# The down projection of a decoder layer as seven block products instead of eight

## The diff under test

The down projection is computed in 32 sets (8 groups of inner features by 4 quarters of the output features), each of 7 block products of 24 matmuls: 224 products, 5376 matmuls, where there were 64 units of 96, 6144 matmuls. For this each group needs seven operands (three of the four blocks of squared activations and four sums of blocks), each as high and low. They are made set by set during the up projection, by ACT (relu, square, two high parts) and DVE (four sums, two low parts), stored to DRAM, and streamed back in transfers of 1.06 MB into a ring of eleven places. The weight blocks of the down projection are summed by DVE (4 of 7 products) and split by ACT (high) and DVE (low) product by product, as in the up projection; POOL has no work there any more. The products accumulate in PSUM in a chain that ACT copies out after the first, sixth and fifth product of a set, and DVE adds banks and copies to h. The scaling by the inverse mean square is taken out of the loop: h is multiplied by the mean square before the down projection and by its inverse at the end, in the last group. Some semaphores are merged, and the signs of some sums in the up projection are turned.

```diff
-DN_PAIRS = D // 512
-DN_UNITS = 2 * DN_PAIRS
+DN_Q = D // 512
+DN_SETS = E_GROUPS * DN_Q
+DN_PRODUCTS = 7 * DN_SETS
...
+OP_PLACES = (4, 5, 6, 7, 12, 13, 0, 1, 2, 14, 15)
+OP_RING = len(OP_PLACES)
...
+    op_in = [at(f"op{r}", [P, 2, 4, HC], F32R, R1 + 8320 * k) for r, k in enumerate(OP_PLACES)]
...
+    rb = at("rb", [P, 2, 4, HC], F32, ZS)
+    sb = at("sb", [P, 4, HC], F32, ZS + 8320)
...
+    oh = at("oh", [P, 7, HC], F32R, SM + 1312)
...
-    f_dram = nc.dram_tensor("ffn_scratch", [2 * UP_SETS, P, 2 * HC], F32, kind="Internal").ap()
+    f_dram = nc.dram_tensor("ffn_scratch", [E_GROUPS, 7, P, 2, 4, HC], F32, kind="Internal").ap()
...
+    def dn_place(n):
+
+        if n == 0:
+            return 0, FIRST
+        if n == DN_PRODUCTS - 1:
+            return DN_SETS - 1, THIRD
+        d, r = divmod(n - 1, 7)
+        return (d + 1, FIRST) if DN_AFTER_FIRST[r] is None else (d, DN_AFTER_FIRST[r])
...
-        def up_store(j, s):
-            sp.wait_ge(s_c11, j + 1)
-            sp.wait_ge(up_out, j * 5 + C21_OUT)
-            sp.dma_start(f_dram[bass.ds(j * 2, 2)].rearrange("m p c -> p m c"),
-                         stg[:, s % 2].rearrange("p n t c -> p n (t c)")).then_inc(s_fst[s % 2], 16)
+        def rows_out(it, s):
+
+            g, k = (it, s - 1) if s else (it + (-1), 3)
+            sp.wait_ge(s_ol, it * 8 + (2 * s - 1))
+            for part_, src in ((0, oh[:, 0:3, :].bitcast(F32)), (1, rb[:, (s - 1) % 2, 1:4, :])):
+                sp.dma_start(f_dram[bass.ds(g, 1), 0:3, :, part_, k, :].rearrange("g o p c -> p (g o) c"), src)\
+                    .then_inc(s_str[(s - 1) % 2], 16)
...
+        def operand_load(g, i):
+
+            o = 7 * g + i
+            if g:
+                sp.wait_ge(s_op[i], 16 * g)
+            sp.dma_start(op_in[o % OP_RING][:, :, :, :].bitcast(F32).rearrange("p s k c -> p (s k c)"),
+                         f_dram[g, DN_OPERAND[DN_USE[i]]].rearrange("p s k c -> p (s k c)"))\
+                .then_inc(s_op[i], 16)
...
+        def rectify_and_square(it, s):
+
+            rows4 = rb[:, (s - 1) % 2, :, :]
+            act.wait_ge(s_c11, it * 4 + s)
+            act.wait_ge(up_out, it * 20 + 5 * s)
+            act.activation(rows4, rows4, ACT.Relu).then_inc(s_sqr, 1)
+            act.wait_ge(s_sqr, it * 8 + (2 * s - 1))
+            act.activation(rows4, rows4, ACT.Square).then_inc(s_sqr, 1)
+
+        def rows_high(it, s):
+            act.wait_ge(s_sqr, it * 8 + 2 * s)
+            wait_from(act, s_str[s % 2], rows_after(it, s - 2))
+            act.activation(oh[:, 0:3, :], rb[:, (s - 1) % 2, 1:4, :], ACT.Copy).then_inc(s_oh, 1)
+
+        def sums_high(it, s):
+            act.wait_ge(s_sum, it * 16 + 4 * s)
+            wait_from(act, s_sts, it * 128 + 32 * (s - 1))
+            act.activation(oh[:, 3:7, :], sb[:, :, :], ACT.Copy).then_inc(s_oh, 1)
+
+        PREPARE = {0: rectify_and_square, 1: rows_high, 3: sums_high}
+
+        def prepare(it, i):
+
+            if isinstance(it, int) and it == 0 and i < 14:
+                if i - 9 in PREPARE:
+                    if i == 10:
+                        act.wait_ge(s_ssum, KD)
+                    PREPARE[i - 9](0, 1)
+            elif i % 7 in PREPARE:
+                PREPARE[i % 7](it, i // 7)
...
+        def dn_high(it, n):
+
+            d, pos = dn_place(n)
+            par = (N_E + UP_SETS + d) % 2
+            if pos == FIRST:
+                act.wait_ge(raw_in[par], it * 32 + landed(N_E + UP_SETS + d))
+            if pos in DN_SUMS:
+                act.wait_ge(ff_sum, it * 16 + (4 * UP_SETS + 4 * d + DN_SUMS[pos]))
+            act.activation(dring_hi[n % 4], dn_weights(d, pos), ACT.Copy).then_inc(ff_hi, 1)
...
+        def dn_slot(it, n):
+
+            d, pos = dn_place(n)
+            act.wait_ge(ff_done, it * 28 + (UP_PRODUCTS + n + 1))
+            chain_copy(it, d, pos)
+            if not (isinstance(it, int) and n + 4 >= DN_PRODUCTS):
...
-        def group(it, g2):
-
-            g = it * 2 + g2
-            static = isinstance(it, int)
-            for c in range(DN_UNITS):
-                v = g2 * DN_UNITS + c + 1
-                if static:
-                    if not (g == E_GROUPS - 1 and c == DN_UNITS - 1):
-                        split_high(2 * N_E + 2 * DN_UNITS * it + v, "tall")
-                else:
-                    split_high(2 * N_E + v, "tall", it, 2 * DN_UNITS)
...
-        pool.wait_ge(up_done, UP_PRODUCTS)
-        with pool.Fori(0, E_GROUPS) as it:
-            for v in range(DN_UNITS):
-                split_low(2 * N_E + v, "tall", it, DN_UNITS)
...
+        def operand_sums_a(it, s):
+
+            b = (s - 1) % 2
+            dve.wait_ge(s_sqr, it * 8 + 2 * s)
+            wait_from(dve, s_sts, it * 128 + 32 * (s - 1))
+            dve.tensor_tensor(sb[:, 0], rb[:, b, ROW_A21], rb[:, b, ROW_A22], ALU.add).then_inc(s_sum, 1)
+            dve.tensor_tensor(sb[:, 2], rb[:, b, ROW_A21], rb[:, b, ROW_A11], ALU.subtract).then_inc(s_sum, 1)
+
+        def operand_sums_b(it, s):
+
+            b = (s - 1) % 2
+            dve.wait_ge(s_sum, it * 16 + (4 * s - 3))
+            dve.tensor_tensor(sb[:, 1], rb[:, b, ROW_A11], sb[:, 0], ALU.subtract).then_inc(s_sum, 1)
+            dve.wait_ge(s_sum, it * 16 + (4 * s - 1))
+            dve.tensor_tensor(sb[:, 3], rb[:, b, ROW_A12], sb[:, 1], ALU.add).then_inc(s_sum, 1)
+            dve.wait_ge(s_oh, it * 8 + (2 * s - 1))
+            dve.wait_ge(s_sum, it * 16 + 4 * s)
+            dve.tensor_tensor(rb[:, b, 1:4, :].bitcast(F32R), rb[:, b, 1:4, :], oh[:, 0:3, :].bitcast(F32), ALU.subtract)\
+                .then_inc(s_ol, 1)
+
+        def sums_low(it, s):
+            dve.wait_ge(s_oh, it * 8 + 2 * s)
+            dve.tensor_tensor(sb[:, :, :].bitcast(F32R), sb[:, :, :], oh[:, 3:7, :].bitcast(F32), ALU.subtract).then_inc(s_ol, 1)
+
+        PREPARE = {1: operand_sums_a, 2: operand_sums_b, 4: sums_low}
+
+        def prepare(it, i):
+
+            if isinstance(it, int) and it == 0 and i < 14:
+                if i - 9 in PREPARE:
+                    PREPARE[i - 9](0, 1)
+            elif i % 7 in PREPARE:
+                PREPARE[i % 7](it, i // 7)
...
+        def dn_low(it, n):
+
+            d, pos = dn_place(n)
+            dve.wait_ge(ff_hi, it * 28 + (UP_PRODUCTS + n + 1))
+            dve.tensor_tensor(dring_lo[n % 4], dn_weights(d, pos), dring_hi[n % 4].bitcast(F32), ALU.subtract)\
+                .then_inc(ff_lo, 1)
+
+        def dn_sums(it, n):
+
+            d, pos = dn_place(n)
+            b11, b12, b21, b22 = (dn_block(d, kk, f) for kk in range(2) for f in range(2))
+            if pos == SECOND:
+                dve.wait_ge(raw_in[(N_E + UP_SETS + d) % 2], it * 32 + landed(N_E + UP_SETS + d))
+                dve.tensor_tensor(b12, b12, b22, ALU.subtract).then_inc(ff_sum, 1)
+            elif pos == SIXTH:
+                dve.wait_ge(ff_lo, it * 28 + (UP_PRODUCTS + dn_turn(d, FIRST) + 1))
+                dve.wait_ge(ff_sum, it * 16 + (4 * UP_SETS + 4 * d + T3))
+                dve.tensor_tensor(b11, b12, b11, ALU.subtract).then_inc(ff_sum, 1)
+            elif pos == FIFTH:
+                dve.wait_ge(ff_lo, it * 28 + (UP_PRODUCTS + dn_turn(d, SEVENTH) + 1))
+                dve.wait_ge(ff_sum, it * 16 + (4 * UP_SETS + 4 * d + T2))
+                dve.tensor_tensor(b12, b22, b11, ALU.add).then_inc(ff_sum, 1)
+            elif pos == FOURTH:
+                dve.wait_ge(ff_lo, it * 28 + (UP_PRODUCTS + dn_turn(d, SECOND) + 1))
+                dve.tensor_tensor(b21, b21, b11, ALU.add).then_inc(ff_sum, 1)
 
         def front():
...
-        def ffn_square(g, c):
-            dve.wait_ge(s_fin[c // 4], g * 16 + 16)
-            dve.scalar_tensor_tensor(out=craw[:, c, :, :], in0=craw[:, c, :, :], scalar=0.0, in1=craw[:, c, :, :],
-                                     op0=ALU.max, op1=ALU.mult).then_inc(s_rsq, 1)
-            dve.wait_ge(s_rsq, g * NJ + (c + 1))
-            dve.tensor_tensor(craw[:, c, :, :], craw[:, c, :, :], rvar[:, :, :], ALU.mult).then_inc(s_rq, 1)
-
-        def ffn_low(g, par, c):
-            dve.wait_ge(s_fh, g * NJ + (c + 1))
-            dve.tensor_tensor(fl[par][:, c, :, :], craw[:, c, :, :], fh[par][:, c, :, :].bitcast(F32),
-                              ALU.subtract).then_inc(s_fl, 1)
...
-        def group(it, g2):
-
-            g = it * 2 + g2
-            more = not (isinstance(it, int) and g == E_GROUPS - 1)
-            for c in range(DN_UNITS):
-                if more:
-                    ffn_square(g + 1, c)
-                u = 2 * N_E + c
-                for e in range(2):
-                    hm = h[:, 2 * c + e, :, :]
-                    dve.wait_ge(pe_halves, g * (2 * DN_UNITS) + (2 * u + 1 + e))
-                    dve.tensor_tensor(hm, PP[:, e, :, 0:HC], hm, ALU.add).then_inc(drained[e], 1)
-                if more:
-                    ffn_low(g + 1, (g2 + 1) % 2, c)
-            for e in range(2):
```

(180 more changed lines are left out.)

442 lines of the change are left out of this document (270 added, 172 removed).

## What the kernel has to compute

```python
def merge_and_ffn(h, ...):
    ...
    z = rms_norm(h, norm_ffn_g)                      # h: 520 tokens x 2048
    a = jnp.square(jax.nn.relu(z @ w_up))            # w_up: 2048 x 8192
    return h + a @ w_down                            # w_down: 8192 x 2048
# then y = rms_norm(h, norm_final_g)
```

## The kernel as it stood

| what | value |
|---|---|
| time, median of 3 runs | 2870.47 us (2868.2 to 2873.42) |
| span of the profiled execution | 2870.6 us |
| PE busy | 2799.1 us (98%), 22714 matmuls |
| DVE busy | 1409.6 us (49%) |
| ACT busy | 903.6 us (31%) |
| POOL busy | 859.6 us (30%) |
| DMA | 353.70 MB, mean 123 GB/s |

### One profiled run, no edit

How to read it: one execution, slowest core, us unless ns; L and a number is a source line. 1 busy time by engine, 2 the same in 40 slices (tenths; PEclk the granted TensorE clock), 3 DMA queues, 4 the chain that set the end, 5 groups by cost and what they waited for, 6 DMA issues and landing times.

```text
span 2870.6 us, 52925 instructions
## 1 busy us (share of the span) xinstructions
PE 2799.1 (98%) x22714; PEld 2728.3 (95%) x22714; DVE 1409.6 (49%) x2130; ACT 903.6 (31%) x1152; POOL 859.6 (30%) x280
## 2 busy tenths in 40 slices
PE   6999999999999999999989999999989999999998
PEld 6998999999999889999989999999989999999998
DVE  4666764653738023322277777777752222223222
ACT  4133223233222133323243434444332222222223
POOL 2443432332336423333300000000034444444441
PEclk9999999999999999999999999999999999999999
DMA  6233332322348434444424343443463233332321
GB/s 191 81 104 98 129 104 71 103 71 78 101 139 295 156 121 133 133 127 132 130 78 140 120 146 123 136 134 124 140 222 119 89 118 118 120 135 99 119 89 60
DMA packets 268621, 353.70 MB, mean 123 GB/s; under 512 B 9706, under 2 KB 199362, under 8 KB 267241
## 3 DMA queue, kind: packets, MB, share of 16 engines
q1 hardware_dynamic: 231955, 294.97, 31.0%
q10 hardware_dynamic: 29262, 30.28, 3.2%
q0 software_dynamic: 7200, 25.30, 2.6%
HBM read 309.51 MB, written 41.19 MB: 122 GB/s over the span
## 4 chain that ended last, share of the span: by engine, by line
PE 84%; issue 6%; DVE 4%; POOL 2%; ACT 2%; DMA 1%; DVEq 1%; ACTq 0%; POOLq 0%
PE PP L1933 55%; PE PP L2305 17%; PE AB L2305 3%; PE PP L1960 3%; POOL lo L1186 2%; PE AB L1945 1%; PE AB L2193 1%; PE AB L2139 1%; PE AB L2130 1%; DVE prod L1603 1%; DMA qb<-q_scratch 1%; PE AB L2021 0%; DVE lo L1702 0%; DVE craw L1827 0%; ACT AB L795 0%
## 5 line engine op out<-in xcount | busy, mean ns | idle before, releaser
L1186 POOL TENSOR_TENSOR lo<-raw,hi 128x2048 fp32r<-128x2048 f32 x168 | 799.0, 4756 | 1886.1 <-ACT hi L774 1210.1
L774 ACT ACTIVATE hi<-raw 128x2048 fp32r<-128x2048 f32 x168 | 321.3, 1913 | 612.1 <-PE PP L1933 594.0
L1933 PE MATMUL PP<-zh,hi 128*128 128x260 f32 x2080 | 439.1, 292 | 2.0 <-DVE dheld L1398 1.1
L1933 PE MATMUL PP<-fh,hi 128*128 128x260 f32 x2048 | 413.9, 283 | 7.3 <-issue 4.9
L1933 PE MATMUL PP<-zh,lo 128*128 128x260 f32 x2080 | 419.8, 283 | 0.0
L1933 PE MATMUL PP<-zl,hi 128*128 128x260 f32 x2080 | 419.5, 283 | 0.0
L1933 PE MATMUL PP<-fh,lo 128*128 128x260 f32 x2048 | 413.2, 284 | 0.0
L1933 PE MATMUL PP<-fl,hi 128*128 128x260 f32 x2048 | 412.5, 283 | 0.0
L1702 DVE TENSOR_TENSOR lo<-raw,hi 128x1024 fp32r<-128x1024 f32 x224 | 274.0, 1225 | 156.2 <-ACT hi L1042 154.9
L1933 PEld LDWEIGHTS PP<-zh,hi 128*128 128x128 f32 x2080 | 321.1, 189 | 20.6 <-issue 17.1
L1042 ACT ACTIVATE hi<-raw 128x1024 fp32r<-128x1024 f32 x224 | 236.7, 1060 | 280.8 <-DVE raw L1719 79.2
(11 more groups left out here) (429 smaller groups left out, 5309.0 us busy)
## 6 DMA issues: line engine op xcount, KB each, us to landing
raw<-in_w_in_dram SPq DMA_DIRECT2D x36, 2048.0 KB, 8.3
raw<-in_w_up_dram SPq DMA_DIRECT2D x32, 2048.0 KB, 9.4
raw<-in_w_down_dram SPq DMA_DIRECT2D x32, 2048.0 KB, 8.1
ffn_scratch<-stg SPq DMA_DIRECT2D x32, 520.0 KB, 2.8
craw<-ffn_scratch SPq DMA_DIRECT2D x16, 1040.0 KB, 6.3
raw<-in_w_out_dram SPq DMA_DIRECT2D x8, 2048.0 KB, 9.7
gates_scratch<-gst ACTq DMA_DIRECT2D x32, 260.0 KB, 3.3
raw<-in_w_attn_out_dram SPq DMA_DIRECT2D x8, 1024.0 KB, 5.4
```

The costliest lines, as they stand in the source:

```text
L774: act.activation(part(hi, kind, u), raw_unit(kind, u), ACT.Copy).then_inc(hi_done, 1)
L1186: pool.tensor_tensor(part(lo, kind, u), raw_unit(kind, u), part(hi, kind, u).bitcast(F32), ALU.subtract)\
L1933: mm = pe.matmul(PP[:, slot, f, 0:HC], w[:, k, P * e:P * e + P], a[:, f, :], start=(k == 0 and n == 0), stop=(k == nk - 1 and n == 2))
```

## Timing with the edit

New time over old: 1.0327, so slower.

The changed kernel took 2964.61 us (median of 4 runs, 2958.1 to 2968.15), the kernel before 2869.82 us (4 runs, 2868.2 to 2873.42). The ratio is 1.0327, with a 95% interval of 1.0314 to 1.034: 95 us slower, though it has 768 matmuls less. The 76 us gain that was forecast did not come.

What follows compares the result with a forecast made beforehand. PE was taken to bound both projections. Fewer matmuls 92, change of projections +4, up projection -6, first down sets -3, last group -9, tail -2: 76 us gained, so 2794 us, range 2775 to 2832.

Steps and rivals of the forecast that it cites:

- The saving: Down projection: 5376 matmuls instead of 6144, at 0.12 us each, take 92 us off the path if PE stays fed.
- its ends: Down projection: about 3 us lost in the first four sets (DVE scaling h), about 9 us in the last group.
- the change of projections: Between up and down projection: 7.3 us of idle PE mostly goes, as the operands are ready; 4 us back.
- the tail: End of the kernel: grows by 1 to 2 us, entered in the sum as 2 us lost.
- The steady down stage stays with PE: Steady down projection: PE sets the pace at 20.1 us a set, DVE needing 18.3 us and ACT half its time.
- share has room: DMA: carries about 200 GB/s instead of 157 and 108, with room left, so no loss was entered.
- A slip of 0 to 0.5 us in many of the 32 sets, 6 us in all: Up projection: 6 us lost, with DVE's work rising from 15.2 to 19.1 of 20.1 us a set.
- waits on ACT: Up projection: DVE waits for ACT, which gets some 4.3 us of its own between high parts; no separate size given.
- The way to the other side: Both projections: DVE and ACT, waiting for each other at 95% load, make 23 us sets, near 2965 us; slower given 0.04.

## Looking back

### Why the prediction was wrong

The main cause of the measured outcome: the change fed PE through two chains of waits that took longer than PE's work (22.9 and 24.0 us a set of 168 matmuls, where PE needs 20.1), and neither was a lack of capacity. Putting the weight transfers ahead of the operand transfers in SP's program took the time from 2964.6 to 2876.3 us, and putting DVE's sum of weight blocks ahead of the low part took it on to 2790.9 us. Those two reorderings, with all work kept, account for 174 us; what then remains is the gain that the saved matmuls pay for.

- **The saving was right.** 768 matmuls at 0.12 us are 92 us. With both orders mended the kernel takes 2790.9 us, next to the 2794 forecast. By the traces of that kernel and of the one before, the down projection gave 78 us (745 to 667) for the 80 that I had with its ends, the change of projections gave 4.5 for 4, and the tail grew by 4 for 2. The up projection, where I had a loss of 6, became 2 us shorter. That is another kernel than the one forecast, so it shows what the saved matmuls are worth and does not make the forecast right.
- **"The steady down stage stays with PE", and DMA's "share has room": the step that failed in the down projection.** The forecast held that DVE's load of 18.3 us a set, under PE's 20.1, and a rate of 200 GB/s left PE fed. Both loads were judged nearly rightly: once the order was mended, DVE worked 17.3 us a set and the transfers ran at 197 GB/s. But a set took 24.0 us. In SP's program a weight transfer whose slot was free stood behind an operand transfer that waited for a product further on, and it landed 4 to 8 us after ACT wanted it, in three sets of four. I compared sums of work and bytes and didn't walk through the waits in SP's program. It cost 87 us: with the weight transfers alone put ahead, the down projection fell from 751 to 664 us. The Trainium skill, Perfetto Trace Analysis, section DMA Instruction — HWDGE (DVE, Sync), has the sequencer wait for a transfer's semaphores and be free for the next instruction only after it has issued it. The trace agrees: the late weight transfer started at 2509.41 us, 0.05 us after the operand transfer ahead of it had been issued.
- **"A slip of 0 to 0.5 us in many of the 32 sets, 6 us in all": the term that was mis-sized in the up projection.** It measured 2.8 us a set in the steady stretch: the up projection took 744 us for 659, 85 us more, and the reorder brought it to 657. DVE's work was no more than I had: I added 3.9 us to its 15.2, and the traces have 15.0 before and 18.3 after. What was wrong is that I took the rest of its 20.1 us for free capacity. DVE's idle time before the change ended at ACT's high parts, 154.9 us or 4.8 us a set. In the 400 us from 1600, two thirds of it (66 of 99 us, 3.3 us a set) were at high parts that had themselves waited for DVE's sum of weight blocks; a third was at high parts that PE had held up, and at most that third was free. The first kind is the hand-over sum, high part, low part, in which DVE stands still though it has work left. Worked out from these rows, 18.3 us of work and 3.3 us of hand-overs are 21.6 us, over PE's 20.1 already, and relu and square, 1.8 us ahead of another high part, come on top. In the changed kernel 18.3 us of work, 2.6 us at sums and 1.8 us behind relu and square make 22.7 of the 22.9 us. I named "waits on ACT" and gave them no size, though the row with 154.9 us lay before me.
- **ACT's new work counted although ACT was half idle.** Narrowing relu and square to one column (which leaves out most of the squaring) shortened a set from 22.9 to 21.1 us and the time to 2915.5 us, in a single run. They stand ahead of a high part that DVE waits for, so they are in series with DVE. With the sum put ahead of the low part they stay at full width and no longer hold PE up.
- **The way to the other side was named and priced too unlikely.** I wrote that DVE and ACT, waiting for each other at 95% load, might make sets of 23 us in both projections and end near 2965 us, and gave slower 0.04. The time was 2964.6. That it fits so closely is luck. In the up projection they did wait for each other, but not from load, for the same work in another order kept PE's pace; in the down projection the time came out alike for another cause, SP's order. Adding the hand-overs to the work, as above, would have made sets over 20.1 us in the up projection the likeliest case.
- **The change of projections came out as said.** The 4.9 us gap that PE had at the first down product is gone: the new first down product follows the last up product at once, at 2181.1 us. The first wait of the down projection, 2.3 us, comes 17 us later.

### What to carry to other kernels

When you add work to an engine that has idle time, look at what ends that idle time. If it is another engine that was itself waiting for this one, the time is the latency of a hand-over and not free: here 3.3 us a set of it before the change were still 2.6 after. Add it to the work before you compare with the period. Put an instruction that another engine waits for ahead of one that doesn't depend on its answer: here that order alone was worth 85 us of 2876. And walk through the program of the engine that issues transfers as a queue in which every wait holds all behind it: a transfer that only needs its slot belongs ahead of one that waits for a later event, even where bandwidth is ample.

### What the runs showed of the hardware

A wait of PE could bring its clock down, but equal waits did not always do so. In the changed kernel the matmuls behind this wait of 2.4 us ran at 1.2 GHz:

```profile
1900.96 0.64 PE L2582 MATMUL PP<-a,hi 128*128 128x260 f32 x2 [2.42 <-DVE rb L2035]
1901.40 0.42 PE L2582 MATMUL PP<-a,lo 128*128 128x260 f32 x1
1901.61 0.64 PE L2582 MATMUL PP<-a,hi 128*128 128x260 f32 x2
```

Three of them take 0.65 us, against 0.36 at 2.4 GHz, so the fourth product took 4.5 us for 2.9 after its wait. In the 400 us from 1600 the trace has 18 such waits. Eleven were 2.4 to 2.7 us long, and a product at 1.2 GHz stands at six of them and not at the other five; seven were 1.0 to 1.4 us long, and the clock stayed at 2.4 GHz. The stretch has a granted clock of 0.97. In 400 us of the down projection the clock fell at 11 of 13 waits, some of only 1.8 us, and it stayed at one of 2.9 us; the granted clock there is 0.94. With DVE's operand work moved back the waits were two of 0.8 to 1.0 us a set, nearly as much in all, and the granted clock was 1.00. The Trainium skill, TensorE: Matmul & The Clock Gate, Part 1, says that idle time of PE brings the clock to half; the traces agree for these waits of 1.8 us and more, though not for each, and show none of it at the waits of up to 1.4 us in the up projection. What decides between waits of one length, no run here shows.

In the up projection the low clock cost no time, since the cycle of DVE and ACT set the period. From one wait at the fourth product to the next it is 22.8 to 23.0 us, whether the clock fell in between or not, and behind a product at 1.2 GHz PE's next wait was the shorter by what that product had cost, 1.0 to 1.4 us for 2.4 to 2.7, each of the six times. Moving the operand work took the low clock away, and its 11 us come from DVE's waits for high parts, 3.9 us a set for 4.4.
